# A two-layer attention and expert kernel: modulation chunks, a PSUM rotation and the put-back rearranged

**Profiler page.** The page is one execution under the profiler, slowest core; times in us unless marked ns, Lnnn a source line. Parts: engine busy times, 40 slices in busy tenths (PEclk is TensorE's granted clock), DMA queues, the critical chain, the costliest instruction groups (busy, mean ns, idle before and its releaser), DMA issues.

```text
span 1177.3 us, 17498 instructions
## 1 busy us (share of the span) xinstructions
PE 1140.2 (97%) x6542; PEld 913.8 (78%) x6542; DVE 756.0 (64%) x1229; ACT 609.1 (52%) x963; POOL 63.7 (5%) x77
## 2 busy tenths in 40 slices
PE   6999998999999998999999999999999998999997
PEld 4777665788888886888888886886699986878886
DVE  4663666442442636757985588856856667568996
ACT  4442565423232324446874475535755545457884
POOL 0100000010000000410000011100000001100000
PEclk9999999999999999999999999999999999999999
DMA  9822546137232328677998588534455547869992
GB/s 364 326 72 72 183 176 264 60 118 157 101 107 96 119 76 318 217 266 233 400 381 286 185 302 334 205 108 143 178 182 185 208 144 264 312 189 328 411 370 76
DMA packets 54611, 250.69 MB, mean 213 GB/s; under 512 B 6304, under 2 KB 7488, under 8 KB 40960
## 3 DMA queue, kind: packets, MB, share of 16 engines
q1 hardware_dynamic: 47888, 225.65, 53.7%
q0 software_dynamic: 6640, 23.92, 5.4%
HBM read 237.45 MB, written 12.10 MB: 212 GB/s over the span
## 4 chain that ended last, share of the span: by engine, by line
PE 90%; DVE 4%; DMA 2%; ACT 2%; issue 1%; SPq 0%; DVEq 0%; ACTq 0%; PEldq 0%
PE bank L1868 24%; PE bank L1870 24%; PE bank L1869 24%; PE bank L2143 3%; PE bank L1958 3%; DMA raw<-weights 2%; PE bank L2168 2%; PE bank L2186 2%; PE bank L2452 1%; PE bank L2078 1%; PE bank L2149 1%; DVE lo L1156 1%; PE bank L1973 1%; PE bank L2484 1%; ACT w_hi L725 1%
## 5 line engine op out<-in xcount | busy, mean ns | idle before, releaser
L1156 DVE TENSOR_TENSOR lo<-raw,w_hi 128x1024 fp32r<-128x1024 f32 x290 | 355.0, 1235 | 221.7 <-ACT w_hi L725 215.5
L725 ACT CAST w_hi<-raw 128x1024 fp32r<-128x1024 f32 x290 | 303.1, 1052 | 268.3 <-PE bank L1870 261.1
L1868 PE MATMUL bank<-h_hi,w_hi 128*128 128x512 f32 (+1 forms) x512 | 176.2, 344 | 2.0 <-DVE h_lo L1216 1.1
L1869 PE MATMUL bank<-h_lo,w_hi 128*128 128x512 f32 (+1 forms) x512 | 174.6, 341 | 0.0
L1870 PE MATMUL bank<-h_hi,lo 128*128 128x512 f32 (+1 forms) x512 | 174.6, 341 | 0.0
L1868 PE MATMUL bank<-w_hi,h_hi 128*128 128x512 f32 (+1 forms) x320 | 126.6, 396 | 1.8 <-DVE h_lo L1616 1.5
L1870 PE MATMUL bank<-w_hi,h_lo 128*128 128x512 f32 (+1 forms) x320 | 123.3, 385 | 0.0
L1868 PEld LDWEIGHTS bank<-h_hi,w_hi 128*128 128x128 f32 x512 | 96.4, 188 | 18.7 <-issue 4.3
L1869 PE MATMUL bank<-lo,h_hi 128*128 128x512 f32 (+1 forms) x276 | 105.9, 384 | 0.0
L1870 PEld LDWEIGHTS bank<-h_hi,lo 128*128 128x128 f32 x512 | 96.3, 188 | 11.6
L1869 PEld LDWEIGHTS bank<-h_lo,w_hi 128*128 128x128 f32 x512 | 96.5, 189 | 11.2
(11 more groups left out here) (321 smaller groups left out, 1956.8 us busy)
## 6 DMA issues: line engine op xcount, KB each, us to landing
raw<-weights SPq DMA_DIRECT2D x104, 1024.0 KB, 5.1
raw<-weights SPq DMA_DIRECT2D x178, 512.0 KB, 6.7
more_raw<-weights SPq DMA_DIRECT2D x38, 512.0 KB, 6.6
y_by_slot<-yring POOLq DMA_DIRECT2D x10, 512.0 KB, 7.9
by_slot<-zeros POOLq DMA_DIRECT2D x5, 512.0 KB, 7.1
x<-tokens SPq DMA_DIRECT2D x4, 512.0 KB, 7.3
nab<-na_bias POOLq DMA_DIRECT2D x2, 1024.0 KB, 11.7
hu<-by_slot POOLq DMA_DIRECT2D x2, 1024.0 KB, 10.6
```

The source lines that it names most:

```text
L725: nc.scalar.copy(w_hi[:, g % N_HI, :], raw_of(c)[:, o:o + HALF]).then_inc(hi_done, 1)
L1156: nc.vector.tensor_tensor(lo_of(c)[:, o:o + HALF], raw_of(c)[:, o:o + HALF], w_hi[:, g % N_HI, :].bitcast(F32), ALU.subtract).then_inc(lo_ ...
L1868: nc.tensor.matmul(o, l_hi, r_hi, start=start, stop=False)
L1869: nc.tensor.matmul(o, l_hi, r_lo, start=False, stop=False)
```

**Starting point.**

- time, median of 3 runs: 1180.97 us (1180.3 to 1183.32)
- the profiled execution's own time: 1179.01 us
- its span in the profile: 1177.3 us
- TensorE matmul (PE) busy: 1140.2 us, 97%
- VectorE (DVE) busy: 756.0 us, 64%
- ScalarE (ACT) busy: 609.1 us, 52%
- chain that ended last: PE 90%, DVE 4%, DMA 2%, ACT 2%, issue 1%
- granted TensorE clock, mean: 0.992 of full speed

**Task.**

```python
for l in range(DEPTH):                                  # 2 layers
    need_ctx = l < DEPTH - 1
    mod = silu_c @ w_ada[l] + b_ada[l]                  # 1024 -> 6144, for the latents
    mod_c = silu_cc @ w_ada[l] + b_ada[l]               # and for the context
    sh1, sc1, g1, sh2, sc2, g2 = jnp.split(mod[:, None, :], 6, axis=-1)
    csh1, csc1, cg1, csh2, csc2, cg2 = jnp.split(mod_c, 6, axis=-1)
    h_lat = rmsnorm(x_lat, norm1_g[l]) * (1.0 + sc1) + sh1
    h_ctx = rmsnorm(x_ctx, norm1_g[l]) * (1.0 + csc1) + csh1
    y_lat, y_ctx = token_mixers(h_lat, h_ctx, ...)      # two attentions, an FFT, gated merge, w_out
    x_lat = x_lat + g1 * y_lat
    h_lat = rmsnorm(x_lat, norm2_g[l]) * (1.0 + sc2) + sh2
    x_lat = x_lat + g2 * grouped_moe(h_lat, ...)        # 16 experts in 4 groups, 2 of one group per token
    if need_ctx:
        x_ctx = x_ctx + cg1 * y_ctx
        h_ctx = rmsnorm(x_ctx, norm2_g[l]) * (1.0 + csc2) + csh2
        x_ctx = x_ctx + cg2 * grouped_moe(h_ctx, ...)
return rmsnorm(x_lat, final_norm_g)

def merge_branches(h, o_a, o_b, o_c, w_gate, b_gate, w_br_mla, w_br_na, w_br_ft, w_out):
    g_a, g_b, g_c = jnp.split(jax.nn.sigmoid(h @ w_gate + b_gate), 3, axis=-1)
    return (g_a * (o_a @ w_br_mla) + g_b * (o_b @ w_br_na) + g_c * (o_c @ w_br_ft)) @ w_out
```

**Patch.** The groups of pairs become 4, 5, 3, 2, 4, 2 instead of 4, 4, 4, 2, 4, 2: the second group of the first attention has five pairs (nine in both), the first routing three. The places of the halves beside the attention items are listed anew. The bank rotation is rounded up to bank 0 ahead of each layer's merge. In expert steps 4 to 11 the block of turned rows comes after the first weight half and the turned hidden rows instead of after the second half. The first put-back turns three blocks, finishes them, and goes on block by block. The first half of the group between the layers moves from the put-back to the norm behind it, the second half behind that norm. In the second layer's first expert step the four high by high products of the first weight half are issued ahead of the wait for the low parts.

```diff
-            s["ada_at"] = ((0, 0, 1, 3, 5, 7, 9, 11, 15, 15, 15, 17, 17, 17, 19, 19) if l == 0
+            s["ada_at"] = ((0, 0, 1, 3, 5, 7, 9, 11, 13, 15, 15, 17, 17, 19, 19, 19, 21, 21) if l == 0
                            else (0, 0, 7, 7, 7, 9, 9, 9))
...
             s["merge"] = []
+            turn[0] += -turn[0] % 8
             for j in range(N_MERGE):
...
-        for n in (4, 4, 4, 2, 4, 2):
+        for n in (4, 5, 3, 2, 4, 2):
             groups.append([groups[-1][-1] + 1 + r for r in range(n)])
...
             if 4 <= i < 12:
-                return {1: KB + i - 4}
+                return {0: KB + i - 4}
...
                     n = len(groups[g])
-                    l, c = pairs[groups[g][0]][0]
-                    o = l * V_LAYER + V_BADA + 2 * c
-                    for r in range(n):
+                    for r, m in enumerate(groups[g]):
+                        l, c = pairs[m][0]
+                        o = l * V_LAYER + V_BADA + 2 * c
                         ins = nc.vector.tensor_tensor(
-                            mod[:, l, 2 * c + 4 * r:2 * c + 4 * r + 4, :],
+                            mod[:, l, 2 * c:2 * c + 4, :],
                             bank[b][:, 0:8 * n].rearrange("p (a w) -> p a w", w=2 * n)[:, :, 2 * r:2 * r + 2],
-                            vec[:, o + 4 * r:o + 4 * r + 4].rearrange("p (a o) -> p a o", o=1).to_broadcast([P, 4, 2]), ALU.add)
+                            vec[:, o:o + 4].rearrange("p (a o) -> p a o", o=1).to_broadcast([P, 4, 2]), ALU.add)
...
                 claim(res[1])
                 if n == 1:
-                    condition_half(groups[g_back][0], 1)
+                    claim(plan[0]["ada_back"][0])
+                    condition_half(groups[g_back][0], 0)
                 elif n > 1:
                     unread(res[1][0], 1)
                 pe.wait_ge(spread_done, n + 1)
...
                 if l > 0:
+                    condition_half(groups[g_back][0], 1)
                     condition(groups[g_back][1])
...
+                    early = l > 0 and i == 0 and a == 0
+                    if early:
+                        pe.wait_ge(hi_done, 2 * s + 1)
+                        for kb in range(2):
+                            pe.wait_ge(gshi_done, KB // 2 * l + 1)
+                            for u_, (b, was) in zip(units_of(l, i), L["gu"][i]):
+                                nc.tensor.matmul(bank[b][:], h_hi[:, kb, u_ * P:u_ * P + P], wide(s, kb, 0, 512, 512)[0],
+                                                 start=(kb == 0), stop=False)
                     pe.wait_ge(lo_done, 2 * s + a % 2 + 1)
...
-                            ins = three(bank[b][:], hh, hl, wh, wl, kb == 0, kb == KB - 1)
+                            if early:
+                                nc.tensor.matmul(bank[b][:], hh, wl, start=False, stop=False)
+                                ins = nc.tensor.matmul(bank[b][:], hl, wh, start=False, stop=False)
+                            else:
+                                ins = three(bank[b][:], hh, hl, wh, wl, kb == 0, kb == KB - 1)
...
                     if i < n_step:
                         up(i, 0)
-                        if 0 in blocks:
-                            rows_turned(blocks[0])
                     if 0 < i < n_step:
                         turn(i - 1)
+                    if 0 in blocks:
+                        rows_turned(blocks[0])
...
-                back_turned(range(6))
+                back_turned(range(6) if l > 0 else range(3))
                 for m in range(6):
+                    if l == 0 and m >= 3:
+                        back_turned((m,))
                     back_last(m)
...
-                    if r == 1 and l == 0:
-                        claim(L["ada_back"][0])
-                        condition_half(groups[g_back][0], 0)
-                    elif r > 0 and l > 0:
+                    if r > 0 and l > 0:
                         unread(after[1][0], 1)
```

**Estimate beforehand.** TensorE, busy 97% of the span, was taken to set the time. Gains of 4.1 + 0.5 + 2.1 + 0.9 + 1.2 = 8.8 us gave 1172.2 us, range 1168 to 1177.

**Outcome.** Run time went down by 0.61%.

| | before | after |
|---|---|---|
| time, median of 5 runs | 1180.97 us (1180.30 to 1183.32) | 1174.86 us (1171.13 to 1177.97) |
| ratio, 95% interval | | 0.9939 [0.9923, 0.9955] |
| the profiled execution's own time | 1179.01 us | 1175.8 us |
| its span in the profile | 1177.3 us | 1174.1 us |
| PE / DVE / ACT busy | 1140.2 / 756.0 / 609.1 us | 1142.4 / 755.3 / 609.0 us |

The medians lie 6.1 us apart. The two profiled executions lie 3.2 us apart: that of before was 2.0 us faster than its median, that of after 0.9 us slower.

A forecast was written before the change was run, and what follows sets the result against it.

The forecast's parts named there:

- The halves moved past it: Modulation halves moved past the first put-back were said to fall where TensorE waited anyway, costing and gaining 0.
- First routing: Two late halves and their loads leave; the gather then waits only for the permutation, starting about 454.3 us: 4.1 us gained.
- First attention: Two halves of about 1.0 us each arrive; the copied-rows wait and other idle time absorb them: 0.5 us gained.
- Second merge from bank 0: Starting at bank 0, output products no longer need the bank VectorE reads last: 2.1 us gained.
- Four high products ahead of the low parts: In the second routing, four high products fill the 1.5 us wait for the low parts: 0.9 us gained.
- Put-back in blocks: In the first put-back, turning three blocks first starts VectorE's chain of additions some 1.2 us earlier.
- The expert blocks turned earlier: Turning blocks earlier in the expert steps gains 0, as TensorE is full there.
- The way to the other side: Modulation chunks hold weight slots late in first attention; four late first-merge loads cost 14.4 us, ending at 1186.6; slower: 0.04.

**Why the prediction was right, and what in it was wrong.**

The kernel went from 1180.97 to 1174.86 us, ratio 0.9939 [0.9923, 0.9955]. The forecast was 1172.2 us, in the range of 1168 to 1177: faster, as forecast, but by 6.1 us instead of 8.8. **The cause of the gain is the new grouping of the modulation's pairs: put alone into the kernel before, it took 0.66% off (ratio 0.9934 [0.9912, 0.9957], 7.8 us). The cause of the shortfall is the first half (a chunk of 1 MB of modulation weights) of the group between the layers, which was moved from the put-back to the norm behind it, so that the load into its weight slot came late: the two moved halves alone cost 0.35% (1.0035 [1.0017, 1.0053], 4.1 us).** That the time fell into the range is in part luck, since two misses of opposite sign met: in the profiled executions the first attention gave 3.38 us where 0.5 was forecast, and the way from the put-back to the second attention gave back 6.51 us where nothing was forecast.

Point by point, as the prediction put it:

- **"The halves moved past it fall where TensorE waited anyway: 0."** This step failed. It looked only at TensorE's time. The first half also frees a slot of the weight ring, and the fourth chunk of its group is loaded into that very slot. Moved behind the sums, the half ended at 724.4 us although the sums before it came 7.6 us earlier than in the kernel before; the load landed at 731.5, and TensorE stood 3.5 us for it. Changed back, with all else of the change kept, the half ended at 716.8, the wait was gone, put-back and norm took 19.62 instead of 24.39 us, and the kernel took 1169.87 us, a ratio of 0.9902 [0.9875, 0.9928]. The low clock in the norm's sums is not the main cause: other work in the half's old place brought the slowed sums back from 3.55 to 1.93 us, but the wait for the load stayed, at 3.76 us, and so did the time, at 0.9942 [0.9919, 0.9966].
- **First routing, 4.1 us by starting the gather when the permutation is there.** Right, and so was the limit named. The gather began 4.1 us earlier against the stage's start, waiting 1.76 us for the permutation. Half a microsecond went back, because the gather took 6.09 instead of 5.58 us, with the granted clock at 0.50 in its middle: 3.6 us were left at the first expert product. With the new grouping alone the clock stayed at 1.00 there, the gather took 4.82 us, and the stage got 4.4 us shorter. So the size of this term hangs on the clock, which the prediction left out.
- **First attention, 0.5 us.** Right in direction and far too small: the stage got 3.38 us shorter, although it got two halves more to do. The prediction subtracted the halves from the idle time of the present order. But with no group to turn at item 20 the scores of the last two items came 2.5 us earlier (203.35 instead of 205.83 us), and with them, as I read it, the softmax of VectorE and ScalarE on which the end of the attention waits. A part of it is the clock: in the kernel before it fell behind the wait for the copied rows, and these scores and the transposes behind them took 1.86 and 1.97 us; after, it stayed at 1.00, and they took 1.51 and 1.06. The gain belongs to the grouping: with that alone the stage took 79.71 us, as in the changed kernel, against 83.09 before.
- **Second merge from bank 0, 2.1 us.** Right: the wait of 2.1 us for VectorE's read of the bank no longer occurs (with the new grouping alone it stayed, at 2.0), and the stretch from the second attention to the second routing got 2.38 us shorter.
- **Four high products ahead of the low parts in the second routing, 0.9 us.** Wrong: 0. The wait of 1.50 us did shrink to 0.22, but TensorE then met VectorE's low parts of the following weight halves, 0.18 and 0.36 us, and left the stretch no earlier than before (22.92 against 22.93 us). TensorE's timeline of the changed kernel there:

```profile
981.50 1.16 PE L2436 MATMUL bank<-w_hi,h_hi 128*128 128x512 f32 x4
982.88 0.47 PE L2453 MATMUL bank<-lo,h_hi 128*128 128x512 f32 x1 [0.22 <-DVE h_lo L1617]
...
985.13 0.50 PE L1869 MATMUL bank<-w_hi,h_hi 128*128 128x512 f32 x1 [0.18 <-DVE lo L1157]
...
989.32 0.50 PE L1869 MATMUL bank<-w_hi,h_hi 128*128 128x512 f32 x1 [0.36 <-DVE lo L1157]
```

  The low parts set the pace there, and they came no sooner: VectorE wrote the one that ends the last of these waits from 988.04 us on, 3.52 us earlier than before, and the whole kernel was 3.49 us ahead when it entered the stage. VectorE makes them from ScalarE's high parts, and ScalarE had to wait for the first weights of the stage, 4.43 us after and 4.46 before.
- **Put-back in blocks, 1.2 us.** Right: 0.89 us up to the last of the three sums. It could not last, since the late load set the end of the stage.
- **The expert blocks turned earlier: 0.** Right: 0.19 us over all experts of the first layer.
- **The way to the other side, a first merge short of weights.** It did not happen: from the first gate product to the routing it took 230.76 us, and 230.75 before. The same danger, a slot held too long by a modulation chunk, was real at another place, and that was the one the prediction priced at zero.

What stays open: how the 4.1 us split exactly into the wait, the slow sums and the slow latent products behind the wait. The added work recovered 1.0 us inside the stretch and nothing that shows in the time, so the wait is the larger part. The slow latent products go with the wait: from the first of them to the turn of the group's rows it took 7.9 us in the three kernels with a late load (the change, the change with the added work, and the kernel before with only the halves moved) and 6.3 to 6.4 us in the three without. In the kernel before with only the new grouping, whose halves stand in their old places, the last sums happened to be slow (3.06 us) too, without any wait for the load: put-back and norm took 21.61 us there, against 20.26 before and 25.54 with the two halves moved alone.

**What to carry to other kernels.**

An instruction that is moved into idle time still moves the moment at which it frees its buffer: before pricing such a move at zero, look up which load next goes into that buffer and how long it takes to land (7 to 8 us for 1 MB here). When several waits are removed, a chain that was hidden behind them becomes the next limit, so a stage's gain is judged by when its last input arrives, not by the sum of its idle time. The Trainium skill, in "DMA: Bandwidth & Descriptors", section "Bandwidth", lists 6.15 us for a transfer of 1 MB, issued by GpSimd and counted only while the DMA engines are busy with it. The runs here, with loads issued by SyncE, show 7.1 to 8.3 us from the slot's release to the product, at a DMA share of 0.94 to 0.98.

**What was not expected of the hardware.**

The clock fell in or just behind the sums of the norm in every kernel here, and a microsecond of matrix work more or less ahead of them goes with it, but does not settle it. Without products of 256 columns ahead of the third sum, the last 16 instructions of one column took 3.55 us in the change and 3.48 in the kernel before with only the halves moved, and in the change the granted clock was 0.50 (1.2 GHz) from 720 to 725 us. With such products there they took 1.98 us in the kernel before and 1.93 both with the halves put back and with the added work, but 3.06 in the kernel before with only the new grouping. The gather of the first routing, too, ran at either clock behind nearly the same wait: behind a wait of 1.76 us for the permutation its clock fell to 0.50 in the change, and behind one of 1.73 us it stayed at 1.00 with only the new grouping. After the wait of 3.5 us for the late load the first products of 512 columns took 0.63 us, a few microseconds later 0.39, and the stretch from the latents to the attention was 1.49 us longer. The Trainium skill ("TensorE: Matmul & The Clock Gate", "Part 1: The HAM clock gate") says that the throttled state is the default and that activity releases it; these rows agree in that the clock fell where TensorE had waits or only sums to do, and rose again when products of 256 and 512 columns ran.

The profiled executions differ in one more way. In the second merge, whose products have 256 columns, one of the three loads of a stationary operand, that ahead of the product with the weights' low part, takes 188 ns in some executions and 192 in others; the other two take 188 in all. Instructions on the tile `o_sp` (minimum, median, maximum in ns, first and last start in us), the kernel before:

```profile
L1870 PEld LDWEIGHTS bank<-o_sp,lo x64: 187/188/188, 872.2 to 942.6; 128*128 128x128 f32 x64
```

and the kernel before with only the new grouping:

```profile
L1870 PEld LDWEIGHTS bank<-o_sp,lo x64: 192/192/192, 868.5 to 941.6; 128*128 128x128 f32 x64
```

The same 623 products take 70.4 us in the one and 73.1 in the other, at a granted clock of 1.00 in both. The change itself and the change with the halves put back had 188; the change with the added work, and the kernel before with only the halves moved, had 192. Each kernel has only one such execution here, so whether this goes with the kernel or with the execution is not shown, nor what sets it. So the spans of two single executions can differ by some 3 us in a stage that the edit leaves as it is, which is why the ratios above, and not the spans, decide.
